# Gate and up products of a mixture of experts: 512 columns at once with partial sums in four column groups, added and turned by four products

### Which function is being tuned?

```
def run(args):
    xb, e = args
    hid = jax.nn.silu(xb @ w_gate[e]) * (xb @ w_up[e])
    return hid @ w_down[e]
```

### What does the change do?

Gate and up products of all experts but each layer's last: the block k of 128 input features goes to column group k mod 4, with all 512 hidden columns moving past at once, so that each group holds a partial sum over two of the eight blocks: gate in `wk[0]`, up in `wk[2]`, 128 x 512 each (`in_parts`, 8 calls in place of 32). The bank is copied to `gu` in SBUF, with every fourth column brought together (gate by ScalarE, up by VectorE, one buffer for both), and `turn` multiplies each 128 columns of `gu`, as the stationary side, by `pick`: that adds the four partial sums and puts the hidden features on the partitions, in one go (4 calls with a moving side of 32 columns, gate into `wk[1]`, up into `wk[0]`). SiLU then reads the turned gate and VectorE's product writes `hidT` directly; its transpose goes. TensorE's order in an expert is: gate, up, (the first quad's combining, for the fifth expert), turn gate, turn up, (spreading of the gates, now into `wk[2]`, for the first expert of a quad), wait for `hidT_ready`, down. The copies wait on `moe_used`, which TensorE now raises at the end of gate and of up. The last expert keeps the old form (`in_columns`) and order.

```diff
@@ -228,6 +228,7 @@
...
+        gu = at(AT_A + 3904, "gate_or_up_parts", [P, 512])
@@ -316,7 +317,8 @@
...
-names = ("sel_ready", "gath_ready", "xg_copied0", "xg_copied1", "gu_ready", "silu_done", "hid_done",
+names = ("sel_ready", "gath_ready", "xg_copied0", "xg_copied1", "gate_copied", "gate_turned", "up_copied",
+         "up_turned", "last_gu_ready", "silu_done", "last_hid_done",
@@ -1029,6 +1031,14 @@
...
+    def turn(dst):
+        for k in range(4):
+            last = nc.tensor.matmul(dst[:, k * SLOTS:(k + 1) * SLOTS], gu[:, k * P:(k + 1) * P], C("pick"),
+                                    start=True, stop=True)
+        return last
@@ -1118,41 +1128,65 @@
...
-                def up_or_gate(part):
+                final = i == GROUPS - 1 and e == PER - 1
+                def weights_of(part):
...
-                    w_ = wide(moe_slot(l, i * BODY_UNITS + 3 * e + part))
+                    return wide(moe_slot(l, i * BODY_UNITS + 3 * e + part))
+                def in_parts(part):
+                    w_ = weights_of(part)
+                    if part == 1 and e % 4 == 1:
+                        pe.wait_ge(m["g_copied"], it * 2 + (quad + 2))
...
+                        j = k % 4
+                        last = nc.tensor.matmul(wk[2 * part][32 * j:32 * j + 32, :], xe[:, k, :], w_[:, k, :],
+                                                start=(k < 4), stop=(k >= 4))
+                    last.then_inc(moe_used[l], 1)
+                def in_columns(part):
+                    w_ = weights_of(part)
+                    for k in range(DC):
...
-                up_or_gate(0).then_inc(moe_used[l], 1)
-                if e % 4 == 0:
-                    pe.wait_ge(m["gsel_ready"], it + 1)
-                    for c in range(TC):
-                        last = nc.tensor.matmul(
-                            wk[1][:, tok(c)], gsel[:, c, e:e + 4, :].rearrange("p e s -> p (e s)"),
-                            ident, start=True, stop=True)
-                    last.then_inc(m["g_ready"], 1)
-                final = i == GROUPS - 1 and e == PER - 1
...
+                    in_columns(0).then_inc(moe_used[l], 1)
...
-                up_or_gate(1).then_inc(m["gu_ready"], 1)
+                    in_columns(1).then_inc(m["last_gu_ready"], 1)
+                    combine(1, 3, (1,))
+                else:
+                    in_parts(0)
+                    in_parts(1)
+                    if e == 4:
+                        combine(0)
+                    pe.wait_ge(m["gate_copied"], n_ + 1)
+                    turn(wk[1]).then_inc(m["gate_turned"], 1)
+                    pe.wait_ge(m["up_copied"], n_ + 1)
+                    turn(wk[0]).then_inc(m["up_turned"], 1)
+                    if e % 4 == 0:
+                        pe.wait_ge(m["gsel_ready"], it + 1)
+                        for c in range(TC):
+                            last = nc.tensor.matmul(
+                                wk[2][:, tok(c)], gsel[:, c, e:e + 4, :].rearrange("p e s -> p (e s)"),
+                                ident, start=True, stop=True)
+                        last.then_inc(m["g_ready"], 1)
+                pe.wait_ge(m["hidT_ready"], n_ + 2)
...
-                    combine(1, 3, (1,))
-                if e == 4:
-                    combine(0)
-                pe.wait_ge(m["hidT_ready"], n_ + 1)
-                pe.sem_inc(moe_used[l], 1)
+                    pe.sem_inc(moe_used[l], 1)
+                    pe.sem_inc(m["gate_turned"], 1)
+                    pe.sem_inc(m["up_turned"], 1)
@@ -1498,11 +1532,21 @@
...
-                act.wait_ge(m["gu_ready"], n_ + 1)
-                act.wait_ge(m["hid_done"], n_ + 1)
-                nc.scalar.activation(act_g, wk[0][:, 0:P], ACT.Silu
+                final = i == GROUPS - 1 and e == PER - 1
+                if final:
+                    act.wait_ge(m["last_gu_ready"], r + 1)
+                    act.sem_inc(m["gate_copied"], 1)
+                else:
+                    if i == 0 and e == 0:
+                        act.wait_ge(pool_s, G.at(f"gates{l}"))
+                    act.wait_ge(moe_used[l], n_ * 3 + (RING + 1))
+                    nc.scalar.activation(gu.rearrange("p (k q) -> p k q", k=4),
+                                         wk[0][:, :].rearrange("p (q k) -> p k q", k=4), ACT.Copy
+                                         ).then_inc(m["gate_copied"], 1)
+                    act.wait_ge(m["gate_turned"], n_ + 1)
+                act.wait_ge(m["hidT_ready"], n_ + 1)
+                nc.scalar.activation(act_g, (wk[0] if final else wk[1])[:, 0:P], ACT.Silu
...
-                final = i == GROUPS - 1 and e == PER - 1
@@ -1898,7 +1942,7 @@
...
-    for n in ("hid_done", "g_copied", "y_copied"):
+    for n in ("hidT_ready", "g_copied", "y_copied"):
@@ -1923,18 +1967,31 @@
...
-                dve.wait_ge(m["silu_done"], n_ + 1)
-                dve.wait_ge(m["y_ready"], n_ + 1)
-                by4 = lambda a: a.rearrange("p (q c) -> p q c", c=4)
-                tt(hid.rearrange("p (c q) -> p q c", c=4), by4(wk[0][:, P:2 * P]), by4(act_g), ALU.mult
-                   ).then_inc(m["hid_done"], 1)
-                dve.wait_ge(m["hid_done"], n_ + 2)
-                nc.vector.transpose(hidT.rearrange("p k s -> p (k s)"), hid).then_inc(m["hidT_ready"], 1)
+                if final:
+                    dve.wait_ge(m["silu_done"], n_ + 1)
+                    dve.sem_inc(m["up_copied"], 1)
+                    dve.wait_ge(m["y_ready"], n_ + 1)
+                    by4 = lambda a: a.rearrange("p (q c) -> p q c", c=4)
+                    tt(hid.rearrange("p (c q) -> p q c", c=4), by4(wk[0][:, P:2 * P]), by4(act_g), ALU.mult
+                       ).then_inc(m["last_hid_done"], 1)
+                    dve.wait_ge(m["last_hid_done"], r + 1)
+                    nc.vector.transpose(hidT.rearrange("p k s -> p (k s)"), hid).then_inc(m["hidT_ready"], 1)
+                else:
+                    dve.wait_ge(moe_used[l], n_ * 3 + (RING + 2))
+                    dve.wait_ge(m["gate_turned"], n_ + 1)
+                    nc.vector.tensor_copy(gu.rearrange("p (k q) -> p k q", k=4),
+                                          wk[2][:, :].rearrange("p (q k) -> p k q", k=4)
+                                          ).then_inc(m["up_copied"], 1)
+                    dve.wait_ge(m["silu_done"], n_ + 1)
+                    dve.wait_ge(m["up_turned"], n_ + 1)
+                    dve.wait_ge(m["y_ready"], n_ + 1)
+                    tt(hidT.rearrange("p k s -> p (k s)"), wk[0][:, 0:P], act_g, ALU.mult
+                       ).then_inc(m["hidT_ready"], 1)
...
-                    nc.vector.tensor_copy(gT, wk[1][:, 0:SEQ]).then_inc(m["g_copied"], 1)
+                    nc.vector.tensor_copy(gT, wk[2][:, 0:SEQ]).then_inc(m["g_copied"], 1)
```

### Where does the old version spend its time?

The page is one execution under the profiler, slowest core; times in us unless marked ns, Lnnn a source line. Parts: engine busy times, 40 slices in busy tenths (PEclk is TensorE's granted clock), DMA queues, the critical chain, the costliest instruction groups (busy, mean ns, idle before and its releaser), DMA issues.

```text
span 1233.1 us, 29317 instructions
## 1 busy us (share of the span) xinstructions
PE 940.6 (76%) x13310; PEld 731.4 (59%) x13310; DVE 335.7 (27%) x735; ACT 279.3 (23%) x547; POOL 36.4 (3%) x60
## 2 busy tenths in 40 slices
PE   9999868767666666758999999868757566656665
PEld 6878646545444544546798888746535454434443
DVE  3666412112111111113764554312111110111112
ACT  5654401001000000003644445411000000000002
POOL 1043000000000000000100000000000000000000
PEclk9999979889897887889999999999888797879887
DMA  9647899999999999999963534999999999999995
GB/s 334 246 189 289 331 429 426 424 427 425 426 427 424 428 426 427 426 427 421 402 239 137 205 137 166 393 428 426 425 426 426 427 426 426 427 427 426 427 425 237
DMA packets 40382, 456.49 MB, mean 370 GB/s; under 512 B 4784, under 2 KB 5952, under 8 KB 13888
## 3 DMA queue, kind: packets, MB, share of 16 engines
q1 hardware_dynamic: 40032, 454.04, 88.5%
q0 software_dynamic: 224, 0.55, 0.2%
HBM read 453.53 MB, written 1.05 MB: 369 GB/s over the span
## 4 chain that ended last, share of the span: by engine, by line
PE 47%; DMA 38%; another core or an unknown queue 5%; DVE 4%; issue 3%; ACT 1%; POOL 0%; SPq 0%; DVEq 0%; PEldq 0%; ACTq 0%; POOLq 0%
DMA ring<-in_w_gate 15%; PE wk L1130 12%; DMA ring<-in_w_up 12%; DMA ring<-in_w_down 8%; PE wk L1163 6%; PE wk L652 3%; PE wk L656 3%; PE wk L655 3%; PE wk L1114 3%; DMA ring<-in_units_o 2%; PE total L652 2%; PE total L656 2%; PE total L655 2%; PE wk L639 1%
## 5 line engine op out<-in xcount | busy, mean ns | idle before, releaser
L1130 PE MATMUL wk<-ring,xg 128*32 128x128 f32 x8192 | 296.3, 304 | 158.3 <-DMA ring<-in_w_up 73.9
L1130 PEld LDWEIGHTS wk<-ring,xg 128*32 128x32 f32 x8192 | 254.2, 122 | 208.8 <-DMA ring<-in_w_up 84.5
L1163 PE MATMUL wk<-ring,hidT 128*32 128x256 f32 x2048 | 161.7, 467 | 103.4 <-DMA ring<-in_w_down 69.7
L1163 PEld LDWEIGHTS wk<-ring,hidT 128*32 128x32 f32 x2048 | 73.0, 129 | 176.7 <-issue 155.5
L1930 DVE TENSOR_TENSOR hid<-wk,act_g 128x128 f32<-128x128 f32 x64 | 24.0, 375 | 418.5 <-ACT act_g L1503 418.5
L1503 ACT ACTIVATE act_g<-wk 128x128 f32<-128x128 f32 x64 | 17.7, 277 | 446.4 <-PE wk L1130 446.4
L1517 ACT ACTIVATE ye<-wk 32x256 f32<-32x256 f32 x124 | 46.2, 373 | 274.5 <-PE wk L1163 273.7
L1944 DVE COPY ye<-wk 32x256 f32<-32x256 f32 x124 | 52.6, 424 | 199.6 <-PE wk L1163 198.8
L1678 DVE TENSOR_TENSOR slot_parts<-ring,slot_parts 128x1024 fp32r<-128x1024 f32 (+1 forms) x82 | 98.2, 1246 | 27.4 <-ACT slot_parts L1349 27.2
L1349 ACT ACTIVATE slot_parts<-ring 128x1024 fp32r<-128x1024 f32 (+1 forms) x82 | 83.0, 1071 | 37.2 <-PE wk L652 18.8
L1114 PEld LDWEIGHTS wk<-sel,scaled_rows 128*128 128x128 f32 x512 | 60.7, 197 | 11.9 <-issue 9.2
(11 more groups left out here) (310 smaller groups left out, 1149.4 us busy)
## 6 DMA issues: line engine op xcount, KB each, us to landing
ring<-in_w_gate SPq DMA_DIRECT2D x64, 2048.0 KB, 48.9
ring<-in_w_up SPq DMA_DIRECT2D x64, 2048.0 KB, 48.9
ring<-in_w_down SPq DMA_DIRECT2D x62, 2048.0 KB, 49.0
ring<-in_units_o SPq DMA_DIRECT2D x11, 2048.0 KB, 8.7
ring<-in_w_out_o SPq DMA_DIRECT2D x4, 2048.0 KB, 7.7
ring<-in_w_in_e SPq DMA_DIRECT2D x3, 2048.0 KB, 17.5
ring<-in_w_out_e SPq DMA_DIRECT2D x2, 2048.0 KB, 17.1
ring<-in_w_down SPq DMA_DIRECT2D x4, 1024.0 KB, 47.7
```

Source lines behind the costliest of these rows:

```text
L1130: last = nc.tensor.matmul(wk[0][32 * j:32 * j + 32, part * P:(part + 1) * P], xe[:, k, :], w_[:, k, j * P:(j + 1) * P], start=(k == 0), st ...
L1163: last = nc.tensor.matmul(wk[3][32 * j:32 * j + 32, 0:256], hidT[:, k, :], wd[:, k, j * 256:(j + 1) * 256], start=(k == 0), stop=(k == 3))
```

### What were the times without the change?

| | |
|---|---|
| median of 3 runs | 1233.38 us (1232.70 to 1233.92) |
| the profiled execution, its own time | 1234.93 us |
| its span in the trace | 1233.1 us |
| instructions in the trace | 29317, of them 13310 matmuls and 13310 weight loads on TensorE |
| bytes moved | 456.49 MB, mean 370 GB/s |
| TensorE busy, share of the span | 76% |
| VectorE, ScalarE busy | 27%, 23% |
| mean granted clock of TensorE | 0.904 of full speed |

### What was predicted before the run?

Weight landings, delayed by TensorE's program blocks on half the DMA engines, were taken to bound the expert stages. 1234.93 - 3.8 - 3.8 - 0.3 = 1227.0, or 1225.5 against the median; forecast 1226 us, range 1222 to 1235.

### Did it help?

New time over old: 0.9922, so faster.

| batch | before, median | after, median | ratio, 95% interval |
|---|---|---|---|
| first | 1233.92 us (5 runs) | 1224.70 us (5 runs, 1223.96 to 1226.90) | 0.9922 [0.9903, 0.9941] |
| second | 1233.93 us (23 runs) | 1227.64 us (6 runs, 1223.84 to 1229.57) | 0.9944 [0.9924, 0.9964] |
| third | 1233.34 us (21 runs) | 1226.40 us (5 runs, 1226.08 to 1228.95) | 0.9947 [0.9934, 0.9961] |

The change makes the kernel 6 to 9 us faster. The median of the 16 runs after is 1226.3 us. The profiled execution took 1226.90 us (span 1225.0), 8.0 us less than the profiled one before.

A forecast was written before the change was run, and what follows sets the result against it.

The forecast's parts named there:

- What bounds the kernel: Expert stages: weight landings set their length, dated by TensorE's program blocks on half the DMA engines, 8.1 us late.
- Length of the program: Each expert stage: 4960 fewer TensorE records, 19.8 blocks at 0.19 us, 3.8 us earlier; bounds 0.8 to 4.6.
- Mostly hidden: Skill's rule on program refill: crossing a 16 KiB block costs one queue-tail bump, mostly hidden; this term would be 0.
- first rival: Expert stages: blocks cost nothing, only bytes go, a late last expert eats that; 1232 to 1234 us, chance 0.17.
- Gate and up, streaming at no cost: Gate and up products: 16 records of 512 columns, four abreast, 1.7 us plus 0.2 tail against 1.96; counted 0.
- rival without concurrency: Gate and up: column groups not side by side at 512 columns, 415 us more, about 1650 us; chance 0.03.
- The chain: Between up's last record and down: copy, turns, SiLU, product take 3.5 to 4.0 us, taken 3.8, 2.4 more.
- Covered, "I count 0": Each expert: the longer chain hides behind weight landings with 2.1 us to spare; uncovered 2.4 us each, 149 in all.
- second rival: Expert stages: TensorE becomes the bound if its clock is full under 64% of the time; 1245 us, chance 0.10.
- The sum: Whole kernel: 1234.93 - 3.8 - 3.8 - 0.3 = 1227.0, against the median 1225.5; said 1226.
- The last gate: Second stage's last expert: gate starts when its weights land, 7 to 8 us before 1211.83; warmer clock 0.3 us.
- Release of up, "neither shows": Weight ring: up's slot is left 1.4 us earlier, down's up to 0.9 us later; neither shows, loads being issued ahead.

The follow-up runs named there:

- first profile: The changed kernel, both layers, against the kernel before: first profiled execution after the change, 1226.90 us, span 1225.0 us.
- second profile: The changed kernel run and profiled once more, nothing altered, beside the second batch's runs: median 1227.64 us, profile span 1225.0 us.

### Why was the prediction right?

The forecast of 1226.0 us met 1224.7, 1227.6 and 1226.4, by the mechanism it named. By its steps:

- **What bounds the kernel.** Right: 2 us more of TensorE per expert cost nothing, blocks of program delay the landings. Passed over in the view of waits: 24.2 us of "issue". They did not set the end, but they are the other price of a long program.
- **Length of the program.** The count was right (24 blocks, "24 or 25"), the size of the stage's gain too small: "19.8 blocks at 0.19 us", 3.8 us, measured 4.8, just over the upper bound of 4.6 for three whole rounds. I had shared the lag out evenly over the blocks, but it comes in steps of 1.55 us, one for eight blocks. 20 blocks are two and a half rounds, 3.9 us on average; three are saved at a stage's last half unit, two (3.2 us) at the mixer weights behind it in the first profile.
- **"Mostly hidden".** The rule of the Trainium skill, "Runtime: NRT & Kernel Launch", "Instruction fetch mechanics", was the first rival. The runs go against it while the loads fill the DMA engines: +34 us for GpSimd's blocks, +5.6 us for some ten blocks a stage of TensorE's.
- **Gate and up, streaming at no cost.** Right: 16 records in 3.64 / 2 = 1.8 us, where 1.96 stood. The rival without concurrency is gone.
- **The chain.** "3.5 to 4.0 us, I take 3.8": 3.4. ScalarE's strided copy takes 0.60 us, not up to 1.12.
- **Covered, "I count 0".** This failed at the end of the second profile. At half clock TensorE comes late there, and of the 4.4 us by which the last half unit lands earlier (418.6 in place of 423.0) 2.1 arrive. It is the second rival in small, the thin margin it named. In the first profile the 1.6 us that do not arrive are the landings' own.
- **The sum.** That it came out so near is in part luck: 4.8 where 3.8 stood, and 1.6 us (first profile) or 0.7 and 2.3 (second) that do not arrive, are errors of opposite sign. 9.6 less some 2 is near the forecast's 7.4 (from the median) to 7.9.
- **The last gate.** 0.3 us were taken for a warmer clock; in the first profile it ran in 1.95 us, not 3.38, and started at 1204.78, 7.05 before 1211.83, as expected, but in both profiles it followed the down product, so TensorE and not the load dated it.
- **Release of up, "neither shows".** Not shown wrong against the kernel before; a later release would cost the changed kernel some 1.0 us a stage.

### What carries over to other kernels?

Where loads fill the DMA engines, the program is part of the load: count its records, look for the queue that brings them, and look at the end of the stream for engines that finish late. Fewer, larger instructions then pay on an engine that is not the bound, and idle engines' instructions cost as well. Once the landings come earlier, look at what is late next: here the next layer's weights in the same queue, and TensorE at half clock.

### What was not expected of the hardware?

- The landings of the weights fall back in steps, not evenly: 1.55 us after every eighth block of TensorE's program.
- GpSimd's program came in blocks of 8 KB (0.35 MB / 43) on one DMA engine, as I read the share of 1/16: 26.5 us of lag (1229.5 to 1256), 0.62 us a block. An engine's share of 425 GB/s moves 8 KB in 0.31 us, so a block cost its engine about twice its bytes. TensorE's 16 KB blocks cost 8.1 / (44 / 8) = 1.5 us each on theirs, for bytes worth 0.62. By the earlier trace rows (0.7% of 16 engines over 423 us, 44 blocks) the transfer of such a block takes 1.1 us; where the rest of the 1.5 goes stays open.
- TensorE paused 179.1 us in 53 places when its program grew to some 500 records per expert, with 423 GB/s of loads beside it; at 340 records, 44 blocks a stage, it was already 24.2 us.
